# The shared projection of a hybrid encoder layer: one float32 product per block of columns in place of three split ones, and ten weight buffers in place of three

**Trace summary.** One profiled execution on the slowest core, in us unless ns is written; L12 is line 12 of the kernel. 1 busy time (PEld: TensorE's weight loads), 2 busy tenths in 40 slices (PEclk: granted clock), 3 DMA queues, 4 the chain that ended last, 5 costly groups with the idle time before them and its releaser, 6 DMA issues.

```text
span 560.2 us, 10559 instructions; the slowest of 8 cores (554.9 to 560.2 us)
## 1 busy us (share of the span) xinstructions
PE 476.4 (85%) x4314; PEld 381.9 (68%) x4314; DVE 359.0 (64%) x620; ACT 213.4 (38%) x461; POOL 217.9 (39%) x298
## 2 busy tenths in 40 slices
PE   0489999999999989769877887879897899999973
PEld 0246889999999977636545556668786777668851
DVE  2678355564838137696738779998899745274543
ACT  4444483323343113447522464454543311312211
POOL 0030147444444010000078805995598488600000
PEclk9989999999999999999966797999999999999996
DMA  8999413524233266411010111000103303003001
GB/s 238 311 291 284 159 39 90 190 99 165 81 119 131 84 223 175 143 30 30 28 29 0 30 28 29 24 9 29 30 1 109 120 2 114 2 1 115 4 1 37
DMA packets 22817, 50.80 MB, mean 91 GB/s; under 512 B 1904, under 2 KB 13680, under 8 KB 22768
## 3 DMA queue, kind: packets, MB, share of 16 engines
q1 hardware_dynamic: 22768, 50.12, 28.4%
HBM read 44.34 MB, written 5.77 MB: 89 GB/s over the span
## 4 chain that ended last, share of the span: by engine, by line
PE 26%; DVE 19%; POOL 7%; issue 4%; ACT 2%; DVEq 0%; ACTq 0%; POOLq 0%
PE PS L1596 5%; POOL XS L1182 3%; POOL TMP L1180 3%; DVE INV L1196 3%; PE PS L1605 2%; PE PS L1861 2%; PE PS L1583 2%; DVE MX L1272 2%; PE PS L1349 2%; PE PS L1328 1%; DVE INV L1278 1%; DVE PLACE L1524 1%; PE PS L929 1%; DVE RATES L954 1%; PE PS L1074 1%
## 5 line engine op out<-in xcount | busy, mean ns | idle before, releaser
L721 PE MATMUL PS<-HH,SPLIT 128*128 128x390 f32 x528 | 105.0, 328 | 1.0 <-DVE X L604 1.0
L721 PEld LDWEIGHTS PS<-HH,SPLIT 128*128 128x128 f32 x528 | 86.2, 190 | 6.4 <-issue 5.8
L1182 POOL TENSOR_TENSOR XS<-XS,TMP 128x31 f32<-128x31 f32 (+15 forms) x124 | 74.3, 599 | 9.7
L1180 POOL TENSOR_TENSOR TMP<-NT,XS 128x31 f32<-128x31 f32 (+15 forms) x124 | 69.9, 564 | 9.7
L296 POOL TENSOR_TENSOR SPLIT<-WR,SPLIT 128x1024 fp32r<-128x1024 f32 x11 | 26.6, 2419 | 104.5 <-ACT SPLIT L352 104.5
L1524 DVE TENSOR_TENSOR PLACE<-PS,RH 128x512 f32<-128x512 f32 (+1 forms) x60 | 37.1, 633 | 36.0 <-PE PS L1596 35.9
L721 PE MATMUL PS<-HL,SPLIT 128*128 128x390 f32 (+1 forms) x264 | 57.1, 325 | 0.5 <-DVE HL L576 0.5
L600 DVE SCALAR_TENSOR_TENSOR X<-PS,PRM,X 128x128 f32<-128x128 f32 x72 | 19.4, 344 | 45.7 <-ACT X L390 45.7
L1596 PE MATMUL PS<-PLACE 128*128 128x128 f32 x288 | 43.6, 293 | 2.0 <-DVE PLACE L1524 2.0
L611 DVE RECIPROCAL X<-X 128x1024 f32<-128x1024 f32 (+1 forms) x6 | 36.1, 6012 | 12.6 <-ACT X L400 12.6
L721 PEld LDWEIGHTS PS<-HL,SPLIT 128*128 128x128 f32 x264 | 43.1, 189 | 0.8 <-DVE HL L576 0.8
(11 more groups left out here) (265 smaller groups left out, 987.2 us busy)
## 6 DMA issues: line engine op xcount, KB each, us to landing
WR<-in_w_slots SPq DMA_DIRECT2D x27, 512.0 KB, 4.8
LEFT<-in_w_ada SPq DMA_DIRECT2D x24, 256.0 KB, 9.7
keys<-X SPq DMA_DIRECT2D x8, 576.0 KB, 4.6
KR<-keys SPq DMA_DIRECT2D x12, 384.0 KB, 3.6
X<-in_xt SPq DMA_DIRECT2D x8, 520.0 KB, 10.4
RSTD<-in_w_ada SPq DMA_DIRECT2D x4, 512.0 KB, 4.0
LEFT<-in_w_ada SPq DMA_DIRECT2D x4, 512.0 KB, 4.3
CS<-in_w_ada SPq DMA_DIRECT2D x4, 256.0 KB, 9.9
```

The source lines that it names most:

```text
L721: m = pe.matmul(PS[:, slot_banks(n) + b, 0:hi - lo], w[:, n % 2, k, :], h[:, k, lo:hi], start=(k == 0 and term == 0), stop=(k == KD - 1 an ...
L1180: link(pool.tensor_tensor(t, NT[:, j + 1:32, j].unsqueeze(2).broadcast_to((P, low, left)), XS[:, j, 0:left].unsqueeze(1).broadcast_to((P, ...
L1182: step = pool.tensor_tensor(XS[:, j + 1:32, 0:left], XS[:, j + 1:32, 0:left], t, ALU.add)
```

**Starting point.**

| | us |
|---|---|
| median of 3 runs | 564.06 |
| lowest and highest | 563.92, 564.93 |
| the profiled execution | 562.01 |
| its span on the slowest core | 560.2 |
| spans of the 8 cores | 554.9 to 560.2 |
| TensorE matmuls busy | 476.4 (85%) |
| VectorE, GpSimd, ScalarE busy | 359.0, 217.9, 213.4 |
| the products of the shared slots, busy | 105.0 + 57.1 |

**Computes.**

```python
mod = jnp.einsum('bd,de->be', c_act, w_ada[l]) + b_ada[l]
shift, scale, gate = jnp.split(mod, 3, axis=-1)
h = rms_norm(x, g_pre[l]) * (1.0 + scale[:, None, :]) + shift[:, None, :]
proj = jnp.einsum('btd,dp->btp', h, w_in[l])
q, k, v, g_att, rwkv_in, g_rwkv = jnp.split(proj, split_idx, axis=-1)
y_att = axial_gqa_attention(q, k, v, q_norm_g[l], k_norm_g[l])
rwkv_in = centered_shift(rwkv_in, shift_taps[l])
...
```

**Patch.** The split of h (HH, HL) and of the shared slots' weights (WH, WL) goes, with all its instructions and semaphores; each block of columns is one float32 product of WR by X. The ring WR has ten places instead of three. Keys, unit keys, values and inverse norms lie in KEYS, a tile of their own, instead of in X, and the own slots read the last chunk in X itself, so its copy HO goes too. The places of the modulation weights and the order of the first weight loads follow from that, and GpSimd's memset of VA waits for the modulation products.

```diff
--- before.py
+++ after.py
@@ -128,7 +128,6 @@
     split = ExitStack()
     SPLIT = split.enter_context(nc.sbuf_tensor("SPLIT", [P, 4 * KD * P], F32R, side="right"))
     of_keys, of_q = KVH * T, KVH * PAIRS * CH
-    g["WH"], g["WL"] = (SPLIT[:, u * 2 * KD * P:(u + 1) * 2 * KD * P].rearrange("p (u k n) -> p u k n", u=2, k=KD) for u in range(2))
     g["KHL"] = SPLIT[:, 0:of_keys].rearrange("p (k n) -> p k n", k=KVH)
     g["QH"], g["QL"] = (SPLIT[:, of_keys + u * of_q:of_keys + (u + 1) * of_q].rearrange("p (k n) -> p k n", k=KVH) for u in range(2))
     with ctx:
@@ -145,11 +144,12 @@
     with ExitStack() as st:
         sb = lambda name, shape, dt=F32: st.enter_context(nc.sbuf_tensor(name, shape, dt))
         X = sb("X", [P, KD, XW])
-        HH, HL = sb("HH", [P, KD, XW], F32R), sb("HL", [P, KD, XW], F32R)
-        WRING = 3
+        WRING = 10
         WR = sb("WR", [P, WRING, KD, P])
-        WH, WL, KHL, QH, QL = (g[n] for n in ("WH", "WL", "KHL", "QH", "QL"))
-        HO = sb("HO", [P, KD, HALO])
+        KHL, QH, QL = (g[n] for n in ("KHL", "QH", "QL"))
+        HO = X[:, :, XW - HALO:XW]
+        SCRATCH = sb("SCRATCH", [P, XW])
+        KEYS = sb("KEYS", [P, 6 * UW + T])
         CS = sb("CS", [P, 2, T])
         ROT = sb("ROT", [P, P])
         ONES, FIRST = sb("ONES", [P, 32]), sb("FIRST", [P, P])
@@ -157,17 +157,15 @@
 
         PARTS = 4
         K_OF_PART, COLS_OF_PART = KD // PARTS, D // PARTS
-        in_left = 12
-        not_yet = [WR[:, 2].rearrange("p k n -> p (k n)"), g["PRD"][:, :, :, :].rearrange("p j z n -> p (j z n)"), CS[:, 0], CS[:, 1]]
-        homes = not_yet + [LEFT[:, n * D:(n + 1) * D] for n in range(in_left)]
+        in_left = 9
+        homes = [KEYS[:, n * D:(n + 1) * D] for n in range(7)] + [LEFT[:, n * D:(n + 1) * D] for n in range(in_left)]
         WA = [a[:, u * 2 * COLS_OF_PART:(u + 1) * 2 * COLS_OF_PART] for a in homes for u in range(PARTS // 2)]
         of_part = lambda part: slice(part % 2 * COLS_OF_PART, (part % 2 + 1) * COLS_OF_PART)
-        own_h = HO[:, :, :].rearrange("p a b -> p (a b)")
-        SQX = [LEFT[:, in_left * D:in_left * D + XW], own_h]
+        SQX = [LEFT[:, in_left * D:in_left * D + XW], SCRATCH[:, :]]
         CB = LEFT[:, in_left * D + XW:][:, 0:KD * 32].rearrange("p (k n) -> p k n", k=KD)
-        MODS = own_h[:, 0:HALF]
-
-        flat = X[:, :, :].rearrange("p a b -> p (a b)")
+        MODS = SCRATCH[:, 0:HALF]
+
+        flat = KEYS[:, :]
         KB = [flat[:, u * UW:(u + 1) * UW] for u in range(2)]
         KKB = [flat[:, (2 + u) * UW:(3 + u) * UW] for u in range(2)]
         VB = [flat[:, (4 + u) * UW:(5 + u) * UW] for u in range(2)]
@@ -189,8 +187,8 @@
             "x_squares", "squares_added", "squares_summed", "x_norms", "inverse_x_norms", "inverse_norms_spread", "inverse_norms_taken", "x_normed"))
         s_ident, s_blocks, d_sum = sem("identity_loaded"), sem("other_masks_loaded"), sem("mod_sums")
         d_cb, p_ada, a_mods, p_mod, d_mod = sem("c_spread"), sem("mod_rows"), sem("mod_rows_taken"), sem("mod_turned"), sem("mod_ready")
-        a_h, d_hm, d_h, a_hh, d_hl, a_ho = (sem(n) for n in ("h_by_act", "h_by_dve", "h_ready", "h_hi_ready", "h_lo_ready", "own_h_ready"))
-        a_wh, g_wl, p_mm, p_own = sem("w_hi_ready"), sem("w_lo_ready"), sem("slot_projected"), sem("own_slot_projected")
+        a_h, d_hm, d_h = (sem(n) for n in ("h_by_act", "h_by_dve", "h_ready"))
+        p_mm, p_own = sem("slot_projected"), sem("own_slot_projected")
         a_cen, d_left, d_conv, a_kv = sem("centre_tap"), sem("left_tap"), sem("slot_shifted"), sem("kv_copied")
         a_wd, g_wd = sem("ranks_tanh"), sem("ranks_by_direction")
         a_rev, a_sqk, d_rin, d_kk, a_kkr = (sem(n) for n in ("turned_copy", "key_squares", "inverse_norms", "unit_keys", "unit_keys_turned"))
@@ -235,17 +233,18 @@
                     for n in range(part * 2 // (PARTS // 2), min((part + 1) * 2 // (PARTS // 2), 2)):
                         sp.dma_start(WR[:, n], w_slots[n]).then_inc(s_w[n], 16)
                 sp.dma_start(CST[:, P:KEPT], consts[:, P:KEPT]).then_inc(s_blocks, 16)
-                sp.wait_ge(p_ada, len(not_yet) * PARTS // 2)
-                for n in range(2, WRING):
+                for n in range(2, 4):
                     sp.dma_start(WR[:, n], w_slots[n]).then_inc(s_w[n], 16)
                 sp.dma_start(ROT[:, :], consts[:, CC["rot"]:CC["rot"] + P]).then_inc(s_cst, 16)
                 for z, name in enumerate(("cos", "sin")):
                     sp.dma_start(CS[:, z], consts[:, CC[name]:CC[name] + T]).then_inc(s_cst, 16)
+                for n in range(4, WRING):
+                    sp.dma_start(WR[:, n], w_slots[n]).then_inc(s_w[n], 16)
 
                 def load(n):
                     last = n - WRING
                     if last < FULL:
-                        sp.wait_ge(g_wl, last + 1)
+                        sp.wait_ge(p_mm, last + 1)
                     else:
                         sp.wait_ge(p_own, last - FULL + 1)
                     sp.dma_start(WR[:, n % WRING], w_slots[n]).then_inc(s_w[n % WRING], 16)
@@ -291,10 +290,6 @@
                 pool.wait_ge(g_one, 2)
                 for group in range(4):
                     pool.memset(FIRST[32 * group:32 * group + 1, :], 1.0).then_inc(g_one, 1)
-                def low(n):
-                    pool.wait_ge(a_wh, n + 1)
-                    pool.tensor_tensor(WL[:, n % 2], WR[:, n % WRING], WH[:, n % 2].bitcast(F32), ALU.subtract).then_inc(g_wl, 1)
-
                 def gate_row(k):
                     pool.wait_ge(s_wg[k % 2], 16 * (k // 2 + 1))
                     pool.wait_ge(d_c, 2)
@@ -306,11 +301,8 @@
                         pool.wait_ge(g_wc, k)
                         pool.wait_ge(g_gate, k)
                         pool.tensor_tensor(GSUM, GSUM, WGR[k % 2], ALU.add).then_inc(g_gate, 1)
-                low(0)
-                low(1)
-                low(2)
-                low(3)
                 pool.wait_ge(g_one, 6)
+                pool.wait_ge(p_ada, PARTS * KD)
                 pool.memset(VA[:, :, :, HD:P], 2.0).then_inc(g_one, 1)
 
                 pool.wait_ge(a_wd, 1)
@@ -318,10 +310,8 @@
                 for a in (WD, AD):
                     a = a.rearrange("p (c n) -> p c n", c=NU)
                     pool.tensor_tensor(a, a, flags, ALU.mult).then_inc(g_wd, 1)
-                for n in range(3, FULL):
-                    if n > 3:
-                        low(n)
-                    gate_row(n - 3)
+                for k in range(KD):
+                    gate_row(k)
 
                 pool.wait_ge(s_cst, 48)
                 pool.wait_ge(d_q, 1)
@@ -345,12 +335,6 @@
                 act.wait_ge(p_rs, 1)
                 act.activation(by_quad(RSTD[:, :]), PS[:, 2:6, 0:QUAD], ACT.Copy).then_inc(a_rc, 1)
 
-                def high(n):
-                    act.wait_ge(s_w[n % WRING], 16 * (n // WRING + 1))
-                    if n >= 2:
-                        act.wait_ge(p_mm, n - 1)
-                    act.activation(WH[:, n % 2], WR[:, n % WRING], ACT.Copy).then_inc(a_wh, 1)
-
                 def modulations(part):
                     act.wait_ge(p_ada, KD * (part + 1))
                     if part >= 2:
@@ -361,29 +345,14 @@
                     act.wait_ge(d_xn, k + 1)
                     act.activation(X[:, k], X[:, k], ACT.Identity, scale=AM[:, k:k + 1], bias=BM[:, k:k + 1]).then_inc(a_h, 1)
 
-                def h_high(k):
-                    act.wait_ge(d_h, k + 1)
-                    act.activation(HH[:, k], X[:, k], ACT.Copy).then_inc(a_hh, 1)
                 for part in range(PARTS):
                     modulations(part)
-                    if part == 0:
-                        high(0)
                     act.wait_ge(d_mod, part + 1)
-                    first, end = part * K_OF_PART, (part + 1) * K_OF_PART
-                    modulate(first + 1)
-                    for k in range(first, end, 2):
-                        h_high(k)
-                        if k + 3 < end:
-                            modulate(k + 3)
-                        h_high(k + 1)
-                        if k == 0:
-                            high(1)
-                act.activation(HO[:, :, :], X[:, :, XW - HALO:XW], ACT.Copy).then_inc(a_ho, 1)
+                    for k in range(part * K_OF_PART + 1, (part + 1) * K_OF_PART, 2):
+                        modulate(k)
 
                 def centre(n, dst):
                     act.wait_ge(p_mm, n + 1)
-                    act.wait_ge(d_hl, KD)
-                    act.wait_ge(a_ho, 1)
                     b = slot_banks(n)
                     act.activation(dst[:, 0:6 * CH].rearrange("p (a c n) -> p a c n", a=2, c=3),
                                    PS[:, b:b + 2, 0:390].rearrange("p a (c n) -> p a c n", n=HALO)[:, :, :, 1:CH + 1], ACT.Copy, scale=prm("tap_c", n))
@@ -447,8 +416,6 @@
 
                 for n in range(FULL):
                     consume(n - 1)
-                    if n + 2 < FULL:
```

(24 more changed lines are left out.)

**Predicted.** TensorE, busy 127.28 of 130 us, was taken to set the pace. The sum was 564.06 + 27 (products) - 2 (start) - 4.5 (weight waits) = 584.6 us; 584.5 us was predicted, range 579 to 590.

**Outcome.** Slower: a run takes 3.2% more time than it did.

| | before | after |
|---|---|---|
| median of the runs, us | 564.06 | 583.18 |
| the same without the disturbed runs, us | 564.06 | 582.32 |
| fastest run, us | 562.42 | 580.37 |
| span of the profiled execution, slowest core | 560.2 | 580.4 |
| spans, median of the 8 cores | 556.9 | 578.1 |

The changed kernel is slower: 1.0321 times the time of before, with a 95% interval of 1.0295 to 1.0347.

The account below looks back on a forecast made before the run.

Parts of the forecast that it names:

- The unsplit price: Shared slots: at the norms' 1.68 ns a column, an unsplit float32 block row of 1040 columns takes about 1.76 us.
- the modulation products: Strongest opposing case: their 0.12 us per 256-column record would make a block row 0.98 us; chance of faster 0.05.
- 88 block rows cost 27 us more: Shared slots, 11 slots of 8 rows: each row takes 0.31 us more than its 1.448 us before, 27 us altogether.
- the interleaved start: Start of the shared slots: perhaps 2 us of the added product time does not stay in the total.
- under 1 us: Saving from earlier readiness of the rows of h and no waits for split weights; left out of the sum.
- the ring of ten gives about 4.5 us: Own slots, after the shared slots: nine of sixteen weights already loaded, so about 4.5 us of TensorE's weight waiting goes.
- The relief of ScalarE, VectorE and GpSimd: From 60 to 190 us these engines are busy under 74 us each; the splitting work they save is off the path.

**Why the prediction was right.**

The kernel became slower, by 18 to 19 us between the medians (564.06 to 582.32 or 583.18), where 20.5 us (to 584.5, with 579 to 590 as the range) had been predicted.

**The main cause is the form of the product on the engine that sets the pace.** Where the change acts, TensorE is hardly ever idle: 127.28 of 130 us busy before, 128.77 after, at a granted clock of 1.00 both times, which is the level of 2.4 GHz. One block row (one of 8 blocks along the contraction, 1040 columns) is nine float32r products before, with one record each, and three unsplit float32 products after, with two records each. Between the starts of products the nine take 1.450 us and the unsplit ones 1.750 us. There are 88 such rows: 88 x 0.300 = 26.4 us. With three float32r products per block put back into the changed kernel (of one rounded copy, nothing being split) it took 556.3 us instead of 582.3, and with the unsplit product alone put into the kernel before it took 591.4 us instead of 563.6.

The Trainium skill, FP8 and Floating Point Precision, section TensorE Precision Notes, says that true FP32 makes four passes through the array. This case's trace agrees: 4 x 1040 columns at 2.4 GHz are 1.733 us, and 1.750 were measured. The Trainium skill, TensorE: Matmul & The Clock Gate, section Wait — 56ns, not 53.3ns?, gives 2.5 ns as the fixed cost of a warm matmul. The unsplit records agree with it: (1.750 - 1.733) / 6 is 2.8 ns. The float32r products do not: three passes of 1040 columns would be 1.300 us, and 1.450 were measured. With the three float32r products in the changed kernel those of 390 columns followed 0.18 us apart and those of 260 columns 0.12 us, which is 0.46 ns a column instead of the 0.42 of 2.4 GHz. So their surplus, some 17 ns on 390 columns and 12 ns on 260, grows with the columns and is no fixed cost. Even at that pace nine of them beat three unsplit products.

**The pace was read from the right row.** The unsplit price was taken from the norms' products of 512 columns, whose weight loads follow 0.43 us apart with full weights, and not from the modulation products, which leave 16 records of 256 columns in 1.92 us. That rate would have brought a block row to 0.98 us and the kernel near 520. The changed kernel shows both side by side: its modulation products still leave 16 records in 1.92 us,

```profile
46.32 1.92 PE L642 MATMUL PS<-LEFT 128*32 128x256 f32 x16
```

and its full-width rows take 1.750 us.

**Term by term.** The step "88 block rows cost 27 us more" held: the row after was taken as 1.76 us and measured 1.750, the row before was taken as 1.448 and measured 1.450, which makes 26.4 us. The first own product (the first one behind the shared slots) came only 22.9 us later, so 3.5 us of waits went. The prediction took off 2 us for the interleaved start and named "under 1 us" more for the earlier rows of h and the missing waits for split weights, which its sum left out; this term was too small. Of the 3.5 us, 1.0 was a wait in slot 2 for the taps of slot 0 on VectorE and 0.5 one for the low part of h, both in the trace before and neither after. The rest lies in the start, where TensorE still waits for the modulation weights in either kernel, and was not taken apart.

The step "the ring of ten gives about 4.5 us" held: from the first own product to the barrier it is 35.7 us instead of 40.4, and with a ring of three put back alone that stretch took 40.6 us and the kernel 586.4 us, 4.1 us more. The gain is real and too small to pay for the products.

The relief of ScalarE, VectorE and GpSimd had been called off the path, and nearly was. With the three float32r products put back into the changed kernel, so that none of the splitting is left, the first own product comes at 190.1 us against 193.3 before. Of these 3.2 us 1.5 are the two waits just named, and 0.9 come from block rows of 1.440 us instead of 1.450 (88 x 0.010).

**What was not in the sum**: behind the barrier the code is the same, and yet the profiled execution took 325.8 us there against 323.1 (medians of the cores). It goes with the granted clock. Two cores of the changed kernel over the first 160 us behind the barrier, first core 2, then core 6, the clock being the figure behind the busy times:

```profile
core 2: us, PE busy (x) PEld busy (x) DVE busy (x) ACT busy (x) POOL busy (x), PEclk, DMA share, GB/s
252.00:412.00 160.00, 131.21 (x965) 92.95 (x964) 126.84 (x207) 73.84 (x202) 77.15 (x129) 0.86 0.10 28
252.00:412.00 160.00, 128.17 (x1017) 91.18 (x1016) 133.39 (x218) 75.70 (x212) 78.81 (x132) 0.91 0.10 30
```

Core 2, at 0.86, took 328.7 us from the barrier's first product to the end, core 6, at 0.91, 323.4 us. Over the cores the mean clock of those 160 us was 0.904 before and 0.876 after. It was 0.898 with the three float32r products put back, 0.895 with the unsplit product in the kernel before and 0.886 with the ring of three; the time from the barrier to the end was 324.8, 324.1 and 325.5 us. Whether the change has any part in this was not tried; one profiled execution of each kernel does not tell it from chance. In seven further executions of the kernel before the median core took 557.4 to 560.9 us, where the profiled one had 556.9, so a part of the difference belongs to that one execution. The forecast had no term for this stretch. That the total still came within some 2 us of it is in part luck: this term made the kernel slower, while the waits that the sum left out made it faster.

**What to carry to other kernels.**

Find first which engine sets the pace where a change acts, and count that engine's passes: taking work off three other engines was worth some 3 us here, and fewer instructions are not less time (six records of an unsplit row took longer than nine of a split one). Price a new form of product from a row of the same profile that has the same width of weights, not from a narrow one. A change of two parts should be measured in its parts: here everything but the product form, with no split made at all, was worth 7 us (556.3 against 563.6), and the product form hid it.

**What the runs showed of the hardware that had not been expected.**

The float32r products cost 0.46 ns a column (0.18 us for 390 columns, 0.12 us for 260) where the unsplit ones ran at the 0.42 ns of 2.4 GHz per pass and 2.8 ns a record. What sets this was not tried; without it three passes would be 1.300 us a row instead of 1.450, about 13 us over 88 rows.

In the interleaved start the granted clock fell for some microseconds on some cores and not on others, in the same execution. With the unsplit product in the kernel before, core 0 waited 2.02 us for the low part of h, core 1 had waited 1.53 us for modulation weights a little earlier; both ran the next 4 us at 0.59 and 0.58, close to the lower level of 1.2 GHz, and needed 3.36 and 3.31 us for a row that otherwise takes 2.02. Core 6 waited 2.85 us at the same place and stayed at 1.00. So the length of the last wait does not foretell the clock. What does was not tried.

In the shared slots behind the start it did not fall: from 60 to 210 us TensorE was busy for 148.5 to 149.0 of 150 us on all eight cores of the changed kernel, at a granted clock of 1.00 on each.
